# The last 128 columns of the modulation weights loaded late, and x moved ahead in the load order

## The edit

The loads of the sixteen pieces `ada(k, q)` bring only the first 896 of the 1024 columns (`EARLY`, with `KE` = 7): rows of 3584 bytes. The last 128 columns of all eight k come in two loads, one for each kind, 512 KB each in pieces of 512 bytes, into `ada_rest`. They are issued behind slabs 0 and 1 and after all eight transposes of x (their place in memory is that of x(1) and x(2)), ahead of slab 2. x goes ahead in the order: x(7) is now the fifteenth load, x(3) the sixth instead of the eighth. The sums over the first 896 columns feed the first seven columns of `modc` and `a1`. The last column of each kind is summed by VectorE in sixteen steps of 128 columns (`rest_part`), placed behind `A_lo[:, 4]`; TensorE adds them over partitions behind the products of k = 5; `modulation` for k = 7 follows on VectorE ahead of h for k = 7, and ScalarE waits for it before `A_hi[:, 7]`. VectorE copies x's transposes of tiles 3 and 5 in place of ScalarE; its `scale_part` steps move: two between the tiles of x, six behind them, three and five before. TensorE's `shift_part(k)` stands one tile of x later.

```diff
-        XT_BY_ACT = (3, 5, 6, 7)
+        XT_BY_ACT = (6, 7)
...
             def load_shift(k):
-                sp.dma_start(ada(k, 0), w_ada[k * P:(k + 1) * P, 0:D]).then_inc(ada_full(k), 16)
+                sp.dma_start(ada(k, 0)[:, 0:EARLY], w_ada[k * P:(k + 1) * P, 0:EARLY]).then_inc(ada_full(k), 16)
...
-                sp.dma_start(ada(k, 1), w_ada[k * P:(k + 1) * P, D:2 * D]).then_inc(x_full[k], 16)
+                sp.dma_start(ada(k, 1)[:, 0:EARLY], w_ada[k * P:(k + 1) * P, D:D + EARLY]).then_inc(x_full[k], 16)
...
+            def load_rest(q):
+                sp.wait_ge(ada_late[q], 16)
+                sp.dma_start(ada_rest[:, q], w_ada[:, q * D + EARLY:(q + 1) * D].rearrange("(k p) n -> p k n", p=P)).then_inc(ada_late[q], 16)
+
+            load_x(0)
+            load_shift(0)
+            load_x(1)
+            load_x(2)
+            load_shift(1)
+            load_x(3)
+            load_scale(0)
+            for i in range(4, 6):
                 load_x(i)
...
+                load_shift(i - 2)
+            load_scale(1)
+            for i in range(6, NT):
+                load_x(i)
+                load_shift(i - 2)
+            for k in range(6, KT):
+                load_scale(k - 4)
                 load_shift(k)
...
+            for k in range(4, KT):
+                load_scale(k)
             for kind in range(2):
                 load_in(kind)
+            sp.wait_ge(s_xT, NT)
+            for q in range(2):
+                load_rest(q)
             load_in(2)
...
-            a.copy(macc[0][:], ps[:, 3, :]).then_inc(s_shift, 1)
+            a.copy(macc[0][:, 0:EARLY], ps[:, 3, 0:EARLY]).then_inc(s_shift, 1)
...
+                if k == KE:
+                    act.wait_ge(s_a1, 2)
                 for part in h_parts(k):
                     a.activation(A_hi[:, k, part], xnT[:, k, part], ACT.Identity, scale=a1[:, k:k + 1], bias=modc[:, 0, k:k + 1]).then_inc(s_hhi, 1)
...
+            def modulation(ks):
+                step(v.tensor_tensor(modc[:, :, ks], ps[:, 2, :].rearrange("p (q k r) -> p q k r", q=2, k=KT)[:, :, ks, 0],
+                                     cols[:, ks, ROW_SH:ROW_SC + 1].rearrange("p k q -> p q k"), ALU.add))
+                step(v.scalar_tensor_tensor(a1[:, ks], modc[:, 1, ks], 1.0, cols[:, ks, ROW_G1], ALU.add, ALU.mult))
+                dve.sem_inc(s_a1, 1)
+
+            def rest_part(q):
+                dve.wait_ge(ada_late[q], 32)
+                dst = macc[q][:, EARLY:D]
+                for k in range(KT):
+                    if k == 0:
+                        step(v.tensor_scalar(dst, ada_rest[:, q, k, :], silu_c[:, k:k + 1], None, ALU.mult))
+                    else:
+                        step(v.scalar_tensor_tensor(dst, ada_rest[:, q, k, :], silu_c[:, k:k + 1], dst, ALU.mult, ALU.add))
+                dve.sem_inc(s_macc, 1)
+
+            modulation(slice(0, KE))
...
             for k in range(3, KT, 2):
+                if k == KE:
+                    dve.wait_ge(s_modc, 2)
+                    modulation(slice(KE, KT))
                 h_odd(k)
                 h_low(k)
                 if k + 1 < KT:
                     h_low(k + 1)
+                if k == 3:
+                    rest_part(0)
+                    rest_part(1)
...
-                for h in range(2):
-                    cols_h = slice(h * H, (h + 1) * H)
+                for cols_h in (slice(0, H), slice(H, EARLY)):
                     last = t.matmul(ps[:, 3, cols_h], diag_c[:, k, :], ada(k, 0)[:, cols_h], start=(k == 0), stop=(k == KT - 1))
...
-            columns_of(0, 0, KT)
+            columns_of(0, 0, KE)
             for half in range(2):
                 pe.wait_ge(s_macc, half + 1)
-                last = columns_of(1, half * KT // 2, (half + 1) * KT // 2)
+                last = columns_of(1, half * KT // 2, KT // 2 if half == 0 else KE)
             last.then_inc(s_modc, 1)
...
+                    if k == KE - 2:
+                        for q in range(2):
+                            pe.wait_ge(s_macc, 3 + q)
+                            last = columns_of(q, KE, KT)
+                        last.then_inc(s_modc, 1)
```

More of the change, by code:

```diff
@@ L118, in encoder_block @@
         hsc = at("hsc", oBl + 6 * T4, [P, 2, S], F32)
+        KE = KT - 1
+        EARLY = KE * P
+        ada_rest = at("ada_rest", oB + T4, [P, 2, KT, D - EARLY], F32)
         diag_c = at("diag_c", oBl + 7 * T4, [P, KT, P], F32)
@@ L1166, in scale_part @@
                     dve.wait_ge(s_sigc, 2)
-                    step(v.tensor_scalar(macc[1][:], ada(k, 1), silu_c[:, k:k + 1], None, ALU.mult))
+                    step(v.tensor_scalar(macc[1][:, 0:EARLY], ada(k, 1)[:, 0:EARLY], silu_c[:, k:k + 1], None, ALU.mult))
                 elif k < KT - 1:
-                    step(v.scalar_tensor_tensor(macc[1][:], ada(k, 1), silu_c[:, k:k + 1], macc[1][:], ALU.mult, ALU.add))
+                    step(v.scalar_tensor_tensor(macc[1][:, 0:EARLY], ada(k, 1)[:, 0:EARLY], silu_c[:, k:k + 1], macc[1][:, 0:EARLY], ALU.mult, ALU.add))
                 else:
-                    for part in h_parts(0):
+                    for part in (slice(0, H), slice(H, EARLY)):
                         step(v.scalar_tensor_tensor(macc[1][:, part], ada(k, 1)[:, part], silu_c[:, k:k + 1], macc[1][:, part], ALU.mult, ALU.add))
@@ L1179, in _ @@
                 x_rstd(i)
-                if i in (2, 5):
-                    scale_part((2, 5).index(i) * 2)
+                if i == 3:
+                    scale_part(0)
+                if i == 5:
+                    scale_part(1)
                 if i + 1 < NT:
                     x_mean_square(i + 1)
-                if i == 4:
-                    scale_part(1)
                 if i - 1 in XT_BY_DVE:
@@ L1189, in _ @@
                     parameter_columns()
-            for k in range(3, KT):
+            for k in range(2, KT):
                 scale_part(k)
@@ L1195, in _ @@
             dve.wait_ge(s_cols, 2)
-            step(v.tensor_tensor(modc[:], ps[:, 2, :].rearrange("p (q k r) -> p q k r", q=2, k=KT)[:, :, :, 0], cols[:, :, ROW_SH:ROW_SC + 1].rearrange("p k q -> p q k"), ALU.add))
-            step(v.scalar_tensor_tensor(a1[:], modc[:, 1, :], 1.0, cols[:, :, ROW_G1], ALU.add, ALU.mult))
-            dve.sem_inc(s_a1, 1)
+            def modulation(ks):
[13 more added lines that the diff above has]
+            modulation(slice(0, KE))
             dve.wait_ge(s_xTev, len(XT_BY_DVE))
@@ L1399, in _ @@
                 if j == 2:
-                    dve.wait_ge(s_modc, 2)
+                    dve.wait_ge(s_modc, 3)
                     step(v.tensor_copy(mod2c[:].rearrange("p q k -> p (q k)"), ps[:, 2, 0:3 * KT]))
@@ L1791, in _ @@
             x_transpose(0)
+            x_transpose(1)
             shift_part(1)
-            x_transpose(1)
             pe.wait_ge(s_par, 16 * 8)
@@ L1797, in _ @@
             last.then_inc(s_parT, 1)
-            for i in range(2, 5):
-                shift_part(i)
+            x_transpose(2)
+            for i in range(3, NT):
                 x_transpose(i)
-            for i in range(5, NT):
-                x_transpose(i)
-                shift_part(i)
+                shift_part(i - 1)
+            shift_part(NT - 1)
             wait_xT(pe, NT - 2)
@@ L1948, in x1_transpose @@
                 else:
-                    pe.wait_ge(s_a1, 2)
+                    pe.wait_ge(s_a1, 3)
                 dst = ps[:, 0 if i == NT - 1 else 2, :]
```

13 lines of the change are left out of this document (removed).

## What the kernel has to compute

```python
mod = silu(c) @ w_ada + b_ada                  # w_ada: (1024, 6*1024)
sh1, sc1, gt1, sh2, sc2, gt2 = split(mod, 6)
h = rmsnorm(x, g_norm1) * (1 + sc1) + sh1
z = h @ w_in                                   # (1024,1024) @ (1024, 7*1024)
x = x + gt1 * mixer(z)                         # two convolution mixers, gates, output products
h = rmsnorm(x, g_norm2) * (1 + sc2) + sh2
x = x + gt2 * hier_moe(h)                      # top-1 group of 4, then top-2 of 8 experts
out = rmsnorm(x, g_final)
```

## The kernel as it stood

| | us |
|---|---|
| median of 3 runs | 1584.03 |
| lowest and highest run | 1580.66 and 1584.95 |
| the profiled execution | 1583.94 |
| its span in the trace | 1582.3 |
| TensorE busy in the span | 1550.0 (98%) |

### Profiler output for the unedited kernel

One profiled execution on the slowest core, in us unless ns is written; L12 is line 12 of the kernel. 1 busy time (PEld: TensorE's weight loads), 2 busy tenths in 40 slices (PEclk: granted clock), 3 DMA queues, 4 the chain that ended last, 5 costly groups with the idle time before them and its releaser, 6 DMA issues.

```text
span 1582.3 us, 21224 instructions
## 1 busy us (share of the span) xinstructions
PE 1550.0 (98%) x7122; PEld 1268.6 (80%) x7122; DVE 1306.5 (83%) x1110; ACT 678.2 (43%) x581; POOL 305.8 (19%) x225
## 2 busy tenths in 40 slices
PE   8999999999999999999999999999999999999995
PEld 4788888888888888878888886888888888888883
DVE  5696969797978797798547568999999999999996
ACT  6511011111111110334213125777777777777764
POOL 2000000000000010000001003453344333443341
PEclk9999999999999999999999999999999999999998
DMA  9341323332323231734554337999999999999986
GB/s 358 99 120 67 120 83 106 102 103 83 119 66 119 66 120 54 239 120 133 179 170 162 126 126 294 407 392 393 389 370 387 376 383 397 387 382 395 382 281 256
DMA packets 167951, 352.61 MB, mean 223 GB/s; under 512 B 17479, under 2 KB 91239, under 8 KB 167907
## 3 DMA queue, kind: packets, MB, share of 16 engines
q1 hardware_dynamic: 150836, 309.57, 53.1%
q0 software_dynamic: 16992, 42.32, 8.9%
q10 hardware_dynamic: 81, 0.17, 0.0%
HBM read 324.90 MB, written 46.67 MB: 235 GB/s over the span
## 4 chain that ended last, share of the span: by engine, by line
PE 90%; DVE 3%; DMA 3%; issue 2%; ACT 1%; SPq 0%; POOL 0%; POOLq 0%; DVEq 0%; ACTq 0%
PE ps L1743 28%; PE ps L1745 28%; PE ps L1744 28%; PE ps L2088 2%; DMA xn<-in_x_dram 1%; PE ps L2093 1%; DMA stream<-in_w_ada_dram 1%; DMA d_h<-h 1%; DVE e_lo L1609 0%; DVE f_o L1707 0%; DVE s L1373 0%; DMA e_raw<-in_w_up_dram 0%; PE ps L1952 0%; PE ps L1875 0%; PE ps L1881 0%
## 5 line engine op out<-in xcount | busy, mean ns | idle before, releaser
L1743 PE MATMUL ps<-A_hi,w_hi 128*128 128x512 f32 x1024 | 400.6, 391 | 0.0
L1744 PE MATMUL ps<-A_lo,w_hi 128*128 128x512 f32 x1024 | 398.6, 389 | 0.0
L1745 PE MATMUL ps<-A_hi,w_lo 128*128 128x512 f32 x1024 | 398.6, 389 | 0.0
L1609 DVE TENSOR_TENSOR e_lo<-e_raw,e_hi 128x2048 fp32r<-128x2048 f32 x132 | 301.5, 2290 | 19.8 <-ACT e_hi L990 19.4
L1301 DVE SCALAR_TENSOR_TENSOR conv_acc_b<-glu,colc,conv_acc_b 128x1024 f32<-128x1024 f32 x232 | 298.0, 1285 | 10.2 <-DVE rows L1284 0.6
L990 ACT CAST e_hi<-e_raw 128x2048 fp32r<-128x2048 f32 x132 | 252.3, 1914 | 41.8 <-PE ps L1745 33.2
L1743 PEld LDWEIGHTS ps<-A_hi,w_hi 128*128 128x128 f32 x1024 | 192.5, 188 | 41.0 <-issue 1.2
L1744 PEld LDWEIGHTS ps<-A_lo,w_hi 128*128 128x128 f32 x1024 | 192.4, 188 | 41.0 <-issue 1.2
L1745 PEld LDWEIGHTS ps<-A_hi,w_lo 128*128 128x128 f32 x1024 | 192.4, 188 | 40.0
L1743 PE MATMUL ps<-e_hi,xT_hi 128*128 128x512 f32 x528 | 211.9, 401 | 0.0
L1745 PE MATMUL ps<-e_hi,xT_lo 128*128 128x512 f32 x528 | 206.2, 391 | 0.0
(11 more groups left out here) (355 smaller groups left out, 1978.4 us busy)
## 6 DMA issues: line engine op xcount, KB each, us to landing
e_raw<-in_w_gate_dram SPq DMA_DIRECT2D x132, 512.0 KB, 5.8
e_raw<-in_w_up_dram SPq DMA_DIRECT2D x132, 512.0 KB, 7.6
e_raw<-in_w_down_dram SPq DMA_DIRECT2D x66, 1024.0 KB, 8.3
w_raw<-in_w_in_dram SPq DMA_DIRECT2D x56, 512.0 KB, 4.3
stream<-in_w_ada_dram SPq DMA_DIRECT2D x36, 512.0 KB, 5.8
xn<-in_x_dram SPq DMA_DIRECT2D x8, 512.0 KB, 11.0
ada_a<-in_w_ada_dram SPq DMA_DIRECT2D x8, 512.0 KB, 10.1
d_short<-conv_acc_a POOLq DMA_DIRECT2D x8, 512.0 KB, 4.0
```

The source lines that it names most:

```text
L1609: v.tensor_tensor(e_lo[:, q, :], e_raw[:, q, :], e_hi[:, q, :].bitcast(F32), ALU.subtract).then_inc(gu_lo, 1)
L1743: t.matmul(dst, st_hi, mv_hi, start=first, stop=False)
L1744: t.matmul(dst, st_hi, mv_lo, start=False, stop=False)
L1745: return t.matmul(dst, st_lo, mv_hi, start=False, stop=last)
```

## Forecast, written ahead of the run

TensorE, busy 98% of the span, was taken as the bound. From 1583.94, -2.8 (loads, columns) + 2.8 (wait at k = 5) + 0.5 + 0.4 (k = 7) gave 1584.8 us; own range 1583.4 to 1586.6, full range 1581.5 to 1588.2.

## Timing with the edit

The edit hardly moved the run time (+0.29%).

| | before | after |
|---|---|---|
| median of ten runs each, us | 1582.35 | 1588.58 |
| lowest and highest | 1580.66 and 1585.33 | 1584.60 and 1591.09 |
| profiled execution | 1583.94 | 1585.41 |
| its span | 1582.3 | 1583.7 |

The ratio is 1.0029, with a 95% interval of 1.0019 to 1.0040: 3.0 to 6.3 us slower, around the 0.3% that counts as a change here. The profiled execution, 1585.41, lay inside the forecast's own range.

The account below looks back on a forecast made before the run.

Parts of the forecast that it names:

- The loads: Head: sixteen loads with 3584-byte rows, 142 ns a piece, bring scale 7 and slab 0 2.4 us earlier.
- The rival of 512-byte pieces: Loads: 3584-byte rows moved as 512-byte pieces, scale 7 lands 4.5 us later, time 1591.7; chance 0.04.
- the forecast 38.4: End of the head: `modc` comes at 38.4 instead of 41.20, 2.8 us earlier.
- This part costs nothing: Head: VectorE and ScalarE keep up with the earlier loads; no cost, up to 0.5 us if VectorE is slower.
- the rival of a late x: Head: x, not the weights, is late; `modc` stays near 41.2 less 0.4, time 1587.2; chance 0.03.
- The two late loads: Behind slabs 0 and 1: 1.8 us each, no cost, slab 2 in at 44.2 with 1.6 us of cover.
- The sixteen steps: VectorE ahead of h for k = 5: steps of 128 columns take 6.3 us, bounds 5.4 and 8.1.
- The wait at k = 5: TensorE, ready at 55.9, waits 2.8 us for `A_lo[:, 5]` until 58.7.
- k = 5 opens where it did before: TensorE: the whole 2.8 us gain is gone and k = 5 opens at 58.71 as before.
- k = 7: TensorE: 0.5 us for late columns plus a wait of 0.4 us; opens at 65.0, 0.9 us later.
- The fallen clock: TensorE's pause at k = 5 lowers the clock, costing 1.6 to 3.4 us, time 1586.4 to 1588.2; chance 0.18.
- the sum's +0.9: Whole kernel: -2.8 gained, +2.8 wait at k = 5, +0.5 columns, +0.4 wait at k = 7.

Follow-up runs that it names:

- e6: Kernel before, no edit, one more profiled execution: 1581.65 us.
- e0: Changed kernel again, no edit, timed and profiled: median 1587.28 us, ratio 1.0026 against the kernel before.
- e10: Changed kernel, no edit, one more profiled execution: 1587.24 us.
- e1: Changed kernel with three matmuls whose result nobody reads inside TensorE's wait ahead of k = 5: 1586.17 us, ratio 1.0018 against the kernel before.
- e2: Changed kernel with the sums over the late 128 columns left out, one memset per kind instead: 1583.16 us, ratio 0.9999 against the kernel before.
- e8: Changed kernel with the sixteen steps split, eight behind `A_lo[:, 4]`, eight behind `A_lo[:, 6]`, columns between k = 6's products: 1582.63 us, ratio 1.0001 against before.
- e11: Kernel before, no edit, a third profiled execution: 1585.22 us.
- e4: Kernel before with sixteen idle VectorE steps of 128 columns behind `A_lo[:, 4]`, result never read: 1586.24 us, ratio 1.0020 against the kernel before.
- e3: Changed kernel with the late columns summed by GpSimd instead of VectorE's sixteen steps: 1588.07 us, ratio 1.0030 against the kernel before.
- e7: Changed kernel with the late columns summed by sixteen TensorE matmuls behind the products of k = 3: 1587.83 us, ratio 1.0033 against the kernel before.
- e5: Changed kernel with its new order only: full rows, no late loads, no `rest_part`: 1583.84 us, ratio 1.0004 against the kernel before.
- e9: Kernel before with two idle matmuls instead of one ahead of the columns: 1582.34 us, ratio 1.0002 against the kernel before.

## Afterwards

### Why the prediction was right or wrong

**The loads: right.** A 3584-byte row was taken at 142 ns a piece, 2.4 us of gain for slab 0. Against e6, whose head is undisturbed, slab 0 lands 2.1 us earlier (38.41 to 36.34) and the first product comes 2.3 us earlier. Over all profiles the first cast of slab 0 starts at 38.93 with full rows (six) and at 36.35 with short ones (eight), 2.6 us earlier. The rival of 512-byte pieces, 4.5 us of loss, is dead. `modc` at 37.41 was 1.0 us ahead of the forecast 38.4 because the forecast subtracted from a head with a fallen clock in it. The path was another than the prediction's, which went over scale 7 and VectorE's last step: in e6 and e0 the columns on TensorE follow ScalarE's copy of the shift sum without waiting for the scale, in after with 0.2 us of waiting, and that chain gained about as much (2.3 us). "This part costs nothing" holds in after, e0 and e10; it does not in e1, e2 and e8, where the early fall makes that chain late and `modc` comes at 38.5 to 38.8. So the rival of a late x was half right: VectorE kept up, but TensorE's share of the work on x and the shift has nothing to spare. The two late loads cost nothing, as said: slab 2's high part starts at 44.81 without a wait.

**The sixteen steps: right.** 6.3 us were said, and 49.31 to 55.62 is 6.31. This group of after gives the mean of one, 352 ns against 355 from the line through 512 and 1024 columns:

```profile
L1225 DVE SCALAR_TENSOR_TENSOR s<-ada_rest,silu_c,s 128x128 f32<-128x128 f32 x14 | 4.9, 352 | 0.5
```

The figure of the Trainium skill weighed in the prediction ("VectorE: DVE Perf Modes", the errata section) gives 0.19 us; the measurement decides, and it is 1.8 times that. The section itself says that this row of its table is too low and puts the fixed part at about 150 cycles, an estimated 0.29 us, still under the 0.352. Its advice against small tiles is what this trace bears out.

**The wait at k = 5: mechanism right, size 0.7 us small.** 2.8 us were said; 3.54 us were measured. TensorE would have opened k = 5 at 39.65 + 14.51 = 54.16 (14.51 is e6's distance, 41.91 to 56.42). The prediction used the 15.02 us of the earlier trace rows, the first 2 us of which ran at 1.2 GHz, and so gave VectorE a lead of 3.6 us where it has 3.0.

**"k = 5 opens where it did before": wrong as a statement on the kernel.** It did open near 58.71, at 57.83. But 58.71 was not where before's k = 5 usually is: 56.42 in e6, 56.95 in e11. The loads' gain was worked out right, the payback was worked out right, and their balance was read against a profile that was 2.3 us late by itself. Against e6 the sum for the head is -2.3 (loads and columns) + 3.7 (from 54.16 to 57.83) + 1.1 (late columns and k = 7) = +2.5, with a clock that holds. The prediction had +0.9.

**k = 7: right.** A wait of 0.4 was said and is 0.39; columns and wait together cost 1.1 and not 0.9.

**The fallen clock: right as a rival, wrong in its chance.** It had 0.18 and came in all three profiles. Its price was said to be 1.6 to 3.4 us, and was 1.6, 1.6 and 2.8. What was held against it, that from 24 to 34 us the clock stood with TensorE idle for 1.9 us in ten, was a row about many short gaps. There was no row with a single gap of 3 us behind dense work. The Trainium skill ("TensorE: Matmul & The Clock Gate", the section on HAM oscillation) tells of a kernel whose waits for data send the clock to its lower level each time; the three profiles and e4 agree. Of shorter waits the runs show both: e8, whose longest is 1.77 us, keeps the clock, and e3, with 1.76, 0.99 and 1.82 us within 11 us, does not. So the length of the longest wait is not the whole rule, and no run here gives one. With the fall the sum against e6 is 2.5 + 1.6 = 4.1 us, the difference of 66.01 and 61.86 to 0.1.

So two steps failed: the base, that is the head of one profile taken for that of the kernel, and the fall of the clock, which stood beside the sum with a chance of 0.18 and belonged in it. From the sum's +0.9 to the 3.3 us that separate the kernels at k = 7 on average there are 1.35 us by which the profiled head of before was later than the mean of three (64.15 against 62.80), 2.0 us of fallen clock (mean of 1.6, 1.6 and 2.8) and 0.3 us of the terms behind k = 5 (6.58 against 6.3), less 1.2 us because k = 5 opened at 57.52 on average and not at 58.7. That the forecast of 1584.8 came within 0.6 us of the profiled execution, 1585.41, is luck: the late head of the base, the fall of the clock, the wait and the router, where the two profiles differ by 0.9 us the other way, partly cancel.

**What is open.** The head gives +3.3 us, from three profiles of each kernel; the medians say +3.8 (e0) and +6.2. The head lies within both intervals of the ratio, so it can be the whole. The router is the second place where executions differ. From about 944 to 970 us the clock falls in every profile of both kernels, but not at the same matmuls and not equally long: 3.4, 3.4 and 13.7 us in the three of before, 6.8, 3.4 and 13.7 us in the three of after. From the products near 116 us to about 927 us the distance between any two profiles stays constant; across the router it shifts by -1.1 to +3.0 us against the first profile of before. In the profiles this does not tell the kernels apart: from k = 7 to the end of the span before took 1518.1, 1518.1 and 1521.2 us, after 1517.7, 1517.6 and 1519.9.

The mean granted clock of the timed executions says a little more. Beside e0 the eight of before at 0.994 took 1581.3 us on average and the three at 0.990 took 1585.7; of the changed kernel one at 0.994 took 1584.1 and the four at 0.990 took 1588.0. At the same clock the changed kernel is 2.3 to 2.8 us slower, near the 2.5 us that the sum above gives for a clock that holds. The rest of e0's 3.8 us goes with a lower mean clock, 0.9909 against 0.9922; where in the span the clock was lower, in the head or in the router, the timed executions don't say. Nor does the fall at 57 to 59 seem to come in every execution: two of the 21 of the changed kernel have a mean of 0.994, the same as e6, whose only falls are one of 3.4 us in the router and the one at the very end (from 1565.4). A mean of 0.994 is some 19 us at half the clock, of which the end takes about 15; that leaves room for one more fall, not for the head's and the router's. How often the head's comes is not shown.

### What to carry to other kernels

Before a profile is used as the base of a sum, look whether its own clock fell in the stretch that the change touches; if it did, work the sum out a second time with the clock up, since the next execution may not have the fall. Work put on an engine that runs ahead is free up to its lead (here 3.0 us) and paid in full beyond it; cut it into pieces near or under the lead, in places that lie apart (e8: 3.15 us each). Where the rest makes TensorE stand still in dense work for as long as here, 3.3 to 3.5 us in one piece, add a fall of the clock to the price: here it cost 1.6 to 2.8 us on top of the wait. Several shorter waits close together are not safe either (e3). And when a load is made shorter, look what comes next behind it: here it was a chain on TensorE with nothing to spare.

### What the runs showed of the hardware that was not expected

- The clock fell behind 3.8 us of matmuls with one moving column (e7) although TensorE was not idle in them or in the products ahead of them. It also fell early in the head, at 12 to 13 us, in four of the profiles (e1, e2, e8, e11). The first product then came at 40.8 to 41.0 in the three with short rows, against 39.0 to 39.9 in after, e0, e10, e3 and e7. With full rows the first product of e11 came at 42.48, against 41.91 to 42.66 in e4, e5, e6 and e9, which had no such fall.
- Behind waits of TensorE of 3.3 to 3.5 us in dense work the clock fell in four profiles of four (after, e0, e10, e4); in e0 it fell before the wait was over. In e3 it fell behind 1.76, 0.99 and 1.82 us of waits, in e8 it held through 0.35 and 1.77 us.
- A matmul in float32 with one moving column, two passes in the trace, took 0.24 us, against the 0.227 us at which one pass of 512 columns follows the other.
- GpSimd's `tensor_tensor` in float32 made VectorE's `tensor_tensor` wait for whole instructions: 0.69 became 2.29 us, 0.42 became 1.51.
- The same kernel spreads over 5 us: the 29 runs of before beside e0 lie at 1580.6 to 1585.8, and the faster ones have the higher mean granted clock (0.993 to 0.995 up to 1582.7, 0.990 at 1585.6 and above). Between e6 and e11 3.0 of the 3.6 us come in the router.
- One of e9's twelve executions took 2633.1 us at a mean granted clock of 0.556; it is left out of the ratio, and nothing here explains it.
